# Sixteen copies of the bias vectors in DRAM, and one read per head in place of one read for all heads

### Which function is being tuned?

```python
def window_rel_bias(rel_bias):
    j = jnp.arange(CHUNK)[:, None]            # CHUNK = 64 queries
    m = jnp.arange(A_WIN)[None, :]            # A_WIN = 128 keys
    rel = m - (A_WIN_CHUNKS - 1) * CHUNK - j
    b = rel_bias[t5_bucket(rel)]
    b = jnp.transpose(b, (2, 0, 1)).astype(jnp.float32)
    return b.reshape(A_KV_HEADS, A_GROUP, CHUNK, A_WIN)

scores = jnp.einsum('bnqkgd,bnmkd->bnkgqm', q, kb) * (A_HEAD_DIM ** -0.5)
scores = jnp.where(valid, scores + window_rel_bias(rel_bias)[None, None], NEG)
```

### Which lines change?

The DRAM tensor gets a leading axis of 16 copies, and the write stores each of the 8 vectors 16 times, from the same place in SBUF (96 KB in place of 6 KB). The read is cut in 8 transfers, one for each head, all issued by GpSimd at the same place as the one before; within each, four neighbouring partitions take their windows from one of the 16 copies. What lands in `hank` is the same 64 x 8 x 128 values. TensorE waits for all eight.

```diff
+COPIES = 16
...
-        scratch = nc.dram_tensor("bias_scratch", (A_HEADS, REL), F32, kind="Internal").ap()
+        scratch = nc.dram_tensor("bias_scratch", (COPIES, A_HEADS, REL), F32, kind="Internal").ap()
...
             pool.wait_ge(bvec_done, 1)
-            pool.dma_start(scratch, bvec[:]).then_inc(scratch_out, 16)
+            pool.dma_start(scratch.rearrange("c h r -> h c r"), bvec[:].unsqueeze(1).broadcast_to([A_HEADS, COPIES, REL])).then_inc(scratch_out, 16)
 
             pool.wait_ge(rsx_done, 1)
             for k in range(KT):
                 pool.tensor_tensor(u[:, k, :], u[:, k, :], rs[:], ALU.mult).then_inc(xn_done, 1)
             pool.wait_ge(scratch_out, 16)
-            pool.dma_start(hank[0:CHUNK, :, :], bass.AP(scratch.tensor, 0, [[1, CHUNK], [REL, A_HEADS], [1, WIN]])).then_inc(hankel_in, 16)
+
+            part = CHUNK // COPIES
+            for head in range(A_HEADS):
+                pool.dma_start(hank[0:CHUNK, head, :], bass.AP(scratch.tensor, head * REL, [[A_HEADS * REL + part, COPIES], [1, part], [1, WIN]])).then_inc(hankel_in, 16)
...
-            pe.wait_ge(hankel_in, 16)
+            pe.wait_ge(hankel_in, 16 * A_HEADS)
```

### What does the profiler show before the change?

The page is one execution under the profiler, slowest core; times in us unless marked ns, Lnnn a source line. Parts: engine busy times, 40 slices in busy tenths (PEclk is TensorE's granted clock), DMA queues, the critical chain, the costliest instruction groups (busy, mean ns, idle before and its releaser), DMA issues.

```text
span 264.6 us, 2246 instructions; the slowest of 8 cores (261.3 to 264.6 us)
## 1 busy us (share of the span) xinstructions
PE 217.6 (82%) x867; PEld 80.5 (30%) x867; DVE 88.8 (34%) x176; ACT 50.9 (19%) x96; POOL 20.4 (8%) x21
## 2 busy tenths in 40 slices
PE   1998796999999899999647694898877988877785
PEld 0332232344244334566311221232111222211134
DVE  0247999532314848992341203110100020100004
ACT  2344312334543123230200004100000100100000
POOL 2002995000000000000000000000000000000000
PEclk9999599999999999998858887688888888888888
DMA  6999999999999999999999999999999999999991
GB/s 154 269 343 353 325 350 346 305 351 347 339 337 313 331 350 343 334 359 333 333 359 341 342 338 346 311 315 346 342 346 344 341 350 344 338 346 339 324 301 61
DMA packets 14013, 85.93 MB, mean 325 GB/s; under 512 B 1670, under 2 KB 2350, under 8 KB 5681
## 3 DMA queue, kind: packets, MB, share of 16 engines
q1 hardware_dynamic: 13540, 85.27, 95.9%
q0 software_dynamic: 112, 0.27, 0.5%
q10 hardware_dynamic: 350, 0.25, 0.3%
HBM read 85.50 MB, written 0.27 MB: 324 GB/s over the span
## 4 chain that ended last, share of the span: by engine, by line
DMA 52%; PE 29%; DVE 12%; ACT 3%; SPq 2%; issue 1%; DVEq 0%; ACTq 0%
DMA ring<-w_ffn_gate 24%; PE bank L722 15%; DMA ring<-w_down 12%; DMA ring<-w_br 9%; DVE junk L524 8%; DMA ring<-w_ada 7%; PE bank L802 2%; PE bank L803 2%; PE bank L857 1%; PE bank L913 1%; PE bank L914 1%; PE bank L949 1%; PE bank L779 1%; PE bank L938 1%; SPq L304 1%
## 5 line engine op out<-in xcount | busy, mean ns | idle before, releaser
L722 PE MATMUL bank<-ring,u 128*64 128x512 f32 (+2 forms) x288 | 73.9, 639 | 10.6 <-DMA ring<-w_ffn_up 5.1
L524 DVE CUSTOM_DVE_ANT_0 junk<-ring,csilu,lane 128x1024 f32<-128x1024 f32 x32 | 47.0, 1469 | 16.2 <-DMA ring<-w_ada 15.6
L722 PEld LDWEIGHTS bank<-ring,u 128*64 128x64 f32 x288 | 26.1, 152 | 54.8 <-issue 23.4
L722 PE MATMUL bank<-ring,fT 128*64 128x512 f32 (+1 forms) x136 | 25.5, 521 | 7.2 <-DMA ring<-w_down 5.9
L699 DVE TENSOR_TENSOR sg<-sg,bank 128x512 f32<-128x512 f32 (+1 forms) x3 | 1.9, 642 | 52.1 <-ACT sg L501 52.1
L327 POOL TENSOR_TENSOR u<-u,rs 128x512 f32<-128x512 f32 x8 | 17.1, 2172 | 0.1
L503 ACT ACTIVATE fT<-bank 128x512 f32<-128x512 f32 (+1 forms) x3 | 1.7, 563 | 75.3 <-PE bank L1007 75.3
L722 PEld LDWEIGHTS bank<-ring,fT 128*64 128x64 f32 x136 | 9.2, 154 | 22.8 <-DMA ring<-w_down 11.5
L722 PE MATMUL bank<-ring,csb 128*64 128x512 f32 x64 | 15.5, 605 | 0.0
L759 PE MATMUL bank<-ring,u 128*128 128x256 f32 x16 | 6.4, 483 | 5.2 <-issue 2.6
L722 PE MATMUL bank<-ring,oAT 128*64 128x512 f32 x16 | 5.6, 859 | 6.1 <-DMA ring<-w_br 6.1
(11 more groups left out here) (180 smaller groups left out, 185.9 us busy)
## 6 DMA issues: line engine op xcount, KB each, us to landing
ring<-w_ada SPq DMA_DIRECT2D x16, 1024.0 KB, 18.2
ring<-w_down SPq DMA_DIRECT2D x9, 1024.0 KB, 29.4
ring<-w_gate SPq DMA_DIRECT2D x8, 1024.0 KB, 20.7
ring<-w_ffn_gate SPq DMA_DIRECT2D x8, 1024.0 KB, 33.1
ring<-w_ffn_up SPq DMA_DIRECT2D x8, 1024.0 KB, 32.0
ring<-w_ga SPq DMA_DIRECT2D x4, 1024.0 KB, 12.1
ring<-w_gb SPq DMA_DIRECT2D x4, 1024.0 KB, 12.6
ring<-w_br SPq DMA_DIRECT2D x4, 1024.0 KB, 21.6
```

The costliest lines, as they stand in the source:

```text
L524: product = nc.vector.tensor_tensor_reduce(out=junk[:], in0=w[:, n * D:(n + 1) * D], in1=csilu[:], scale=1.0, scalar=bcol[:, b_at + at + k ...
L722: last = mm(dst[half * T:(half + 1) * T, 0:n], left, w[:, half * n:(half + 1) * n], start=start, stop=stop)
```

### How long did it take before?

| | before |
|---|---|
| median of 3 runs | 265.92 us (265.17 to 266.34) |
| profiled execution, span of the slowest core (core 1) | 264.6 us |
| PE busy | 217.6 us (82%) |
| DVE busy | 88.8 us (34%) |
| ACT busy | 50.9 us (19%) |
| POOL busy | 20.4 us (8%) |
| moved by DMA | 85.93 MB, mean 325 GB/s |
| spans of the eight cores | 261.3 to 264.6 us |

### What was expected?

The prediction took the weight stream on the DMA engines (q1 busy 95.9% of the span) as the bound. Read -0.2 us and write +0.4 us summed to +0.2 us, so 266.1 us, range 264.8 to 267.8 us.

### What happened to the run time?

About level: a run takes 0.27% more time than it did.

| | before | after |
|---|---|---|
| median of 20 runs each | 266.22 us | 266.75 us |
| ratio, 95% interval | | 1.0027 (1.0015 to 1.004) |
| spans of the eight cores in the profiled execution | 261.3 to 264.6 us | 261.1 to 265.5 us |
| PE busy, slowest core | 217.6 us | 202.1 us |
| q0 packets of a core | 112 | 320 |

By the ratio the change costs 0.27%, that is 0.7 us (0.4 to 1.1 us by the interval). It is small, but its interval leaves out zero. Three of the 20 runs before, at 274.2 to 274.9 us, fell in a slower state of the chip; the ratio leaves them out, and the median of the other 17 is 266.01 us.

The account below looks back on a forecast made before the run.

Parts of the forecast that it names:

- the bias's landing is off the path: Bias read into hank: landed at 52.0 us, first used at 83.7; eight issues land near 57 to 58 us, costing nothing.
- The feared case: Eight bias reads run one after another, 9.2 us each, to 116 us, past 83.7: several us more; slower 0.18.
- many small packets make the read three times as dear: Reads and wider write break into small packets between the stream's; 1.28 us becomes three times that, near 268.5 us; slower 0.18.
- the read might gain 0.2 us, and 0.5 us at most: GpSimd's bias read: sixteen sources bring its 1.28 us of engine time towards the stream's 0.75 us.
- the write costs 0.4 us: Write of the copies to DRAM: 90 KB more, 0.26 us at stream rate, perhaps twice that in small packets; +0.4 us.
- The sum of +0.2 us: Whole kernel: -0.2 us for the read and +0.4 us for the write, too small to measure.
- the read's -0.2 us: Bias read from sixteen copies: the gain in engine time entered in the sum, -0.2 us.

### Why the time hardly moved, and went up by 0.27%

**The cause.** Storing the bias vectors 16 times (96 KB in place of 6 KB) is what costs. With that write alone, and the read left in one transfer, the kernel took 1.0029 times the time of before (1.001 to 1.0048), about as much as with the whole change (1.0027, 1.0015 to 1.004). With sixteen of these writes added to the kernel before it took 1.0259 (1.0231 to 1.0287), 0.43 us a write, of which 0.27 us is the write's own packets; what is left to the measured 0.7 us lies within its interval (0.4 to 1.1). The weight stream keeps the 16 DMA engines busy for 95.9% of the span, so what another queue takes from them comes out at the end. Eight more reads of the bias that no engine waits for cost 11.2 us (9.6 to 12.8) by the slowest core and 12.4 us by the mean of the eight, against the 13.1 us of engine time that they took; little was hidden.

**That the bias's landing is off the path** was said, and holds. The last read was expected at 57 to 58 us, some 25 us early; it lands by 55.2 us, 28.7 us ahead of its use, because an issue took 539 ns in place of the 767 ns that were reckoned. The feared case, eight reads one after another until 116 us, did not come: the reads are in flight together. Nor did many small packets make the read three times as dear: the packets for it on GpSimd's queue went from 80 to 256, and their engine time from 1.42 to 1.49 us of all sixteen engines, the mean of the eight cores.

**That the read might gain 0.2 us, and 0.5 us at most,** was reckoned from the gap between its 1.28 us of engine time, read on one core, and the stream's 0.75 us for as many bytes. The gap is real, but sixteen sources don't close it. The eight cores' mean is 1.42 us before and 1.49 us after; the 4096 B packets (306 to 412 ns) became 2048 B packets (144 to 204 ns), the same time per byte. On a chip where the read was dearer, and with eight more reads in the kernel, sixteen copies and the split took 0.15 us off a read of 1.64 us. The read's time per byte, about 1.8 times the stream's, thus has mainly to do with something that both kernels share. Both read short rows, of 512 B, whose start moves by 4 B from one partition to the next. The Trainium skill, "DMA: Bandwidth & Descriptors", section "How a descriptor splits into AXI transactions", says that a read which does not start at a multiple of 256 B starts its first transaction at the multiple below, and that the bytes before its own start are fetched unused and still take time. That would leave the cost where it is with any number of copies, as here, but no run had aligned or longer rows, so neither is shown to be the cause.

**That the write costs 0.4 us** was the term that carried the sign: 0.26 us for the bytes, and a margin for small packets. Its packets took 0.24 us of all sixteen engines, and the small ones among them hardly count (40 of up to 24 B, at 13 ns at most); yet a write costs 0.43 us where sixteen were added. The size came out right by luck, as the reason did not hold: the excess over the packets' own time came from the stream, whose packets took 2.5 us longer in sum beside sixteen writes. Why the stream slows is open.

**The sum of +0.2 us** had the right sign and was low by 0.5 us against 0.7 (0.4 to 1.1). The step that failed is the read's -0.2 us, which was near 0 (+0.06) in the traces of the kernels before and after. Without that gain the sum is some +0.4 to +0.5 us, at the low end of the interval. Part of what is left may be the load on half of the engines: a transfer from 8 partitions goes by 8 engines, and with a write of 768 KB in one transfer the lighter half stood idle at the end (6.6 us of all sixteen engines in the 16 us up to the last weight packet, 3.1 with the same write cut in two). For one write of 96 KB that is, as an estimate, up to 0.24 us: 0.48 us on each of eight engines in place of 0.24 on the mean of sixteen. In the change the idle time was 2.0 us against 1.5 before, but single cores of the kernel before lie between 0.4 and 2.4 us, so its share in the 0.7 us is not shown.

**What a reader should not take for a cause.** PE was busy for 217.6 us before and 202.1 us after, at a granted clock of 0.87 on the slowest core before and 0.961 after. TensorE was faster in the profiled execution of the slower kernel: it waits for the stream, and takes its time out of its waits.

### What carries over to other kernels?

In a kernel whose DMA engines are hardly ever idle, price a side transfer by the engine time that it takes and not by whether anyone waits for it. The small write to DRAM here cost more than that: 0.43 us, 0.27 us of it its own packets. More copies of a small source to read from are only worth their write if the read's packets get shorter per byte; here they did by 0 to 10%, and in the change itself the write cost more than any gain. Read the share of a queue on all cores before believing a difference, and magnify a cost that is below the noise by repeating the same transfer, not by making it bigger: 768 KB in one write cost 6.6 us with packets of 439 ns, 1.5 MB in sixteen small ones 6.9 us with packets of 181.

### What did the runs show of the hardware?

- A transfer's load on half of the engines is not evened out by the stream: with 768 KB on eight engines at 58 to 74 us, the DMA share was 0.56 at 260 to 265 us (0.40 to 0.60 on the eight cores), where the same bytes in two transfers left 0.96 (0.79 to 1.00).
- Writes of 768 KB from 8 partitions took some 16 us on 8 engines or on all 16; on core 0 a packet of 4608 B took 178 ns in a small write, 439 ns in one wide write and 855 ns in two at a time.
- The same stream of 13540 packets took 254.9 us of the sixteen engines beside sixteen small writes, against 252.4 us without them; while the writes went on each 4096 B took 197.8 ns, against 190.7 to 191.7 ns without. Beside 768 KB in one or two wide writes the sum was 252.5 us.
